# The up projection of two of four feed-forward pieces by seven half-size products

### Which function is being tuned?

```python
h = rmsnorm(x, norm1_g)
p = einsum('bsd,de->bse', h, w_in)            # b_gate, c_gate, xc, u, v: 512 columns each
y_a = b_gate * causal_depthwise_conv(c_gate * xc, conv_w)
y_b = u * spatial_gating(layernorm(v), gmlp_ws, gmlp_bs)
y = concatenate([rmsnorm(y_a), rmsnorm(y_b)])
x = x + einsum('bse,ed->bsd', y, w_out)
h2 = rmsnorm(x, norm2_g)
a = relu(einsum('bsd,df->bsf', h2, w_up))     # 1024 -> 4096
x = x + einsum('bsf,fd->bsd', a * a, w_down)  # 4096 -> 1024
return rmsnorm(x, final_g)
```

### Which lines change?

In pieces 1 and 2 of each group the up projection of both tiles is now done by seven half-size products too. For this HT is rewritten with normed values (gain and root), VectorE makes four sums of HT blocks per group, and in the first group it makes sums of w_up blocks, which are stored and read back as those of w_down are. A product that several outputs share is accumulated in one PSUM bank, step by step; between the steps ScalarE copies the partial sum to SBUF, and VectorE adds it to another product. VectorE forms relu(z) * z for two quarters of the output, ScalarE Relu and Square for the other two. Piece 0 of tile b is taken out of PSUM by ScalarE alone (Relu, Square). The order of products and of additions in the down projection changes, the statistics of norm2 come earlier, and the final norm of tile b of a group moves into the mixing of the next group.

```diff
+FASTU = {(g, p) for g in range(NGRP) for p in (1, 2)}
 MATS = ("B11", "B21", "T1", "T2", "T3", "B22", "T4")
...
+            def product(up, g, p, step, mat, j, rhs, ready, bank=None, held=()):
+                ps, done = take((up + step, g, p, j), bank, held)
+                for k in range(4):
+                    ready(k)
+                    wait_w(g, (up + mat, p), k)
+                    ins = e.matmul(ps[:, :], lhsT=weight(g, (up + mat, p), k, 128 * j), rhs=rhs(k),
+                                   start=bank is None and k == 0, stop=k == 3, skip_group_check=True)
+                ins.then_inc(done, 1)
+            def fast_up(g, p, stats=()):
...
+                for u, pair in enumerate(((0, 1), (2, 3))):
+                    for j in pair:
+                        product("u", g, p, "P1", "B11", j, lambda k: HT[:, 0, k, :], scaled(0, 0))
+                        product("u", g, p, "P2", "B21", j, lambda k: HT[:, 0, 4 + k, :], scaled(0, 4))
+                    for j in pair:
+                        product("u", g, p, "P6", "T2", j, s_rhs("S2"), summed("S2"), at("P1", j))
+                    if u in stats:
+                        stats[u]()
+                    for j in pair:
+                        product("u", g, p, "P5", "T1", j, s_rhs("S1"), summed("S1"))
+                        product("u", g, p, "P7", "T3", j, s_rhs("S3"), summed("S3"), at("P1", j))
+                    for j in pair:
+                        product("u", g, p, "P4", "T4", j, lambda k: HT[:, 1, 4 + k, :], scaled(1, 4), at("P1", j))
+                        product("u", g, p, "P3", "B22", j, s_rhs("S4"), summed("S4"), at("P5", j))
             def fast_down(g, p):
 
                 a, b = 2 * g, 2 * g + 1
...
                 for pair in ((0, 1), (2, 3)):
-                    q.wait_ge(s_at[0], at_value(a, p, 7))
                     for j in pair:
-                        product("P1", "B11", j, lambda k: ATY[:, k, :])
-                        product("P2", "B21", j, lambda k: ATY[:, 4 + k, :])
+                        product("", g, p, "P1", "B11", j, lambda k: ATY[:, k, :], acts("11"))
                     for j in pair:
-                        product("P5", "T1", j, lambda k: SM[:, k, :], None, (3, 6))
-                        product("P6", "T2", j, lambda k: SM[:, 4 + k, :], U["P1", g, p, j][0], (4, 7))
+                        product("", g, p, "P2", "B21", j, lambda k: ATY[:, 4 + k, :], acts("12"), None,
+                                [at("P1", i) for i in range(pair[1] + 1)])
+                for pair in ((0, 1), (2, 3)):
                     for j in pair:
-                        product("P7", "T3", j, lambda k: SM[:, 8 + k, :], U["P1", g, p, j][0], (1, 2))
-                        product("P3", "B22", j, lambda k: SM[:, 12 + k, :], U["P5", g, p, j][0], (5, 8))
-                    q.wait_ge(s_at[1], at_value(b, p, 7))
+                        product("", g, p, "P5", "T1", j, lambda k: SM[:, k, :], summed("S1"), None,
+                                [at("P1", i) for i in range(j - j % 2, 4)])
+                        product("", g, p, "P6", "T2", j, lambda k: SM[:, 4 + k, :], summed("S2"), at("P1", j))
                     for j in pair:
-                        product("P4", "T4", j, lambda k: ATY[:, 12 + k, :], U["P1", g, p, j][0])
+                        product("", g, p, "P7", "T3", j, lambda k: SM[:, 8 + k, :], summed("S3"), at("P1", j))
+                        product("", g, p, "P3", "B22", j, lambda k: SM[:, 12 + k, :], summed("S4"), at("P5", j))
+                    for j in pair:
+                        product("", g, p, "P4", "T4", j, lambda k: ATY[:, 12 + k, :], acts("22"), at("P1", j))
 
...
+                out_proj(b, {6: lambda: stat("n2", a)}, 6)
+                up(a, 0, {3: lambda: stat("n2", b)})
+                up(b, 0)
+                fast_down(g, 0)
+                fast_up(g, 1)
+                fast_down(g, 1)
+                fast_up(g, 2)
+                fast_down(g, 2)
+                up(a, 3)
...
+            def scale_ht(m):
+                hm, g = m % 2, m // 2
+                for k in range(8):
+                    q.wait_ge(s_rsf, m + 1)
+                    landed(("up", m, 0, 7) if hm == 0 else ("U", m, 3))
+                    read_before(("out", m, k))
+                    e.scalar_tensor_tensor(out=HT[:, hm, k, :], in0=X[m % 3][:, k, :], scalar=pcol(G2, k),
+                                           in1=RSF[hm][:, :], op0=ALU.mult, op1=ALU.mult).then_inc(s_hs[hm], 1)
+                    yield
+            def sum_ht(g, what):
+                for name, h in what:
+                    lo, hi = 2 * h, 2 * h + 2
...
+                    a11, a12, a21, a22 = (HT[:, i // 2, 4 * (i % 2) + lo:4 * (i % 2) + hi, :] for i in range(4))
+                    if name == "S1":
+                        in0, in1, op = a21, a22, ALU.add
+                    elif name == "S2":
...
+                        in0, in1, op = us("S1", h), a11, ALU.subtract
+                    elif name == "S3":
+                        in0, in1, op = a11, a21, ALU.subtract
+                    else:
...
+                        in0, in1, op = a12, us("S2", h), ALU.subtract
+                    e.tensor_tensor(out=us(name, h), in0=in0, in1=in1, op=op).then_inc(s_us, 1)
+                    yield
+            def fast_up(g, p, work=(), n=0):
+                base = quad_base(g, p)
+                def add(key, part, home, j):
+                    ps, done = landed((key, g, p, j))
+                    read_before((part, g, p, j))
+                    e.tensor_tensor(out=home[:, :], in0=ps[:, :], in1=home[:, :], op=ALU.add).then_inc(done, 1)
+                def finish(key, quad, home, j):
+                    read_before((key, g, p, j))
...
+                    e.scalar_tensor_tensor(out=ATY[:, j + 4 * (quad == "12"), :], in0=home[:, :], scalar=0.0,
+                                           in1=home[:, :], op0=ALU.max, op1=ALU.mult).then_inc(s_c[quad], 1)
+                for u, pair in enumerate(((0, 1), (2, 3))):
+                    for j in pair:
+                        add("uP2", "uP1", RL[j % 2], j)
+                        finish("uP2", "11", RL[j % 2], j)
+                    if u == 1:
+                        sum_acts(g, p, SM_FAST[0:4])
+                    step(work, n)
+                    for j in pair:
+                        add("uP5", "uP7", RSF[j % 2], j)
+                    step(work, n)
+                    for j in pair:
+                        add("uP3", "uP6", RL[2 + j % 2], j)
+                        finish("uP3", "12", RL[2 + j % 2], j)
...
+            def acts_behind(g, ts):
+                work = itertools.chain(scale_ht(2 * g), sum_ht(g, US_ORDER))
+                step(work, 4)
+                step(ts, 1)
+                step(work, 4)
+                step(ts, 1)
+                sum_acts(g, 0, SM_PLAIN[0:1])
+                step(work, 2)
+                step(ts, 1)
+                sum_acts(g, 0, SM_PLAIN[1:2])
+                step(work, 2)
+                step(ts, 1)
+                sum_acts(g, 0, SM_PLAIN[2:5])
...
+                return work
+            def fast_down(g, p, work=(), n=0):
                 a, b = 2 * g, 2 * g + 1
-                first = True
-                for pair in ((0, 1), (2, 3)):
+                late = SM_FAST[4:8] if (g, p) in FASTU else SM_PLAIN[5:8]
+                for u, pair in enumerate(((0, 1), (2, 3))):
                     for j in pair:
                         add_x(("P1", g, p, j), a, j)
-                        if first:
-                            sum_acts(g, p, (("S1", 1), ("S2", 1)))
-                            first = False
+                    sum_acts(g, p, late[2 * u:2 * u + 2])
+                    for j in pair:
                         add_x(("P2", g, p, j), a, j)
+                for u, pair in enumerate(((0, 1), (2, 3))):
                     for j in pair:
                         add_x(("P5", g, p, j), b, 4 + j)
                         add_x(("P6", g, p, j), a, 4 + j)
-                        if j == 0:
-                            sum_acts(g, p, (("S4", 1),))
+                        step(work, n)
                     for j in pair:
                         add_x(("P7", g, p, j), b, 4 + j)
                         add_x(("P3", g, p, j), a, 4 + j)
+                        step(work, n)
                     for j in pair:
                         add_x(("P4", g, p, j), b, j)
+                        step(work, n)
 
...
+                none = iter(())
+                work = itertools.chain(adds("n2", a), adds("n2", b))
+                step(work, 4)
+                for dc in range(8):
+                    add_x(("out", b, dc), b, dc)
+                    step(work, (1, 1, 1, 0, 0, 1, 1, 1)[dc])
+                up(a, 0, itertools.chain(work, scale_ht(b)), 0, (2, 2, 0, 3, 2, 2, 1, 0))
+                left = acts_behind(g, sum_weights("", 0) if g == 0 else none)
```

(188 more changed lines are left out.)

262 lines of the change are left out of this document (142 added, 120 removed).

### What did one profiled run look like?

One profiled execution on the slowest core, in us unless ns is written; L12 is line 12 of the kernel. 1 busy time (PEld: TensorE's weight loads), 2 busy tenths in 40 slices (PEclk: granted clock), 3 DMA queues, 4 the chain that ended last, 5 costly groups with the idle time before them and its releaser, 6 DMA issues.

```text
span 1313.2 us, 20481 instructions; the slowest of 8 cores (1307.9 to 1313.2 us)
## 1 busy us (share of the span) xinstructions
PE 1280.9 (98%) x6359; PEld 588.6 (45%) x6359; DVE 946.5 (72%) x1600; ACT 514.2 (39%) x935; POOL 144.4 (11%) x213
## 2 busy tenths in 40 slices
PE   7899999999999999999999999999999999999997
PEld 5444444444444444444444444444444444444445
DVE  3687777686487877777647977687665787777856
ACT  4424602216364552131646472402346546131133
POOL 1200010120101101111010101120100010201000
PEclk9999999999999999999999999999999999999999
DMA  8992578784744457399293642669748163658203
GB/s 204 159 151 46 109 110 199 116 145 77 183 75 61 101 105 136 81 225 145 65 195 59 126 71 67 111 132 227 123 96 162 33 129 65 123 119 170 56 0 129
DMA packets 84616, 153.78 MB, mean 117 GB/s; under 512 B 4896, under 2 KB 41376, under 8 KB 84512
## 3 DMA queue, kind: packets, MB, share of 16 engines
q0 software_dynamic: 70672, 109.59, 50.0%
q1 hardware_dynamic: 13264, 40.80, 9.8%
q10 hardware_dynamic: 576, 2.10, 0.6%
HBM read 220.10 MB, written 23.07 MB: 185 GB/s over the span
## 4 chain that ended last, share of the span: by engine, by line
PE 79%; DVE 8%; issue 7%; ACT 4%; DMA 2%; DVEq 0%; SPq 0%; ACTq 0%
PE PS L468 33%; PE PS L500 21%; PE PS L338 21%; PE PS L383 2%; DMA X<-xT 2%; DVE YS L825 1%; DVE RL L798 1%; DVE RL L886 1%; DVE ATY L722 1%; ACT ATY L1378 1%; DVE SACC L706 1%; DVE Z L809 1%; DVE YS L838 0%; PE PS L347 0%; ACT SQF L1291 0%
## 5 line engine op out<-in xcount | busy, mean ns | idle before, releaser
L468 PE MATMUL PS<-HT,RING 128*128 128x512 bf16 x2048 | 447.7, 379 | 0.0
L902 DVE TENSOR_TENSOR X<-PS,X 128x512 f32<-128x512 f32 x456 | 306.9, 689 | 94.2 <-PE PS L338 55.6
L1409 ACT ACTIVATE ATY<-RL 128x512 bf16<-128x512 f32 x256 | 157.8, 627 | 480.6 <-DVE RL L924 480.3
L468 PEld LDWEIGHTS PS<-HT,RING 128*128 128x128 bf16 x2048 | 200.3, 98 | 241.0
L924 DVE SCALAR_TENSOR_TENSOR RL<-PS,RSF 128x512 f32<-128x512 f32 x256 | 175.7, 690 | 148.0 <-PE PS L468 118.1
L338 PE MATMUL PS<-HT,RING 128*128 128x512 bf16 x1024 | 230.8, 381 | 7.8 <-DVE YS L838 5.2
L338 PE MATMUL PS<-ATY,RING 128*128 128x512 bf16 (+1 forms) x1088 | 226.3, 366 | 1.5 <-DVE ATY L722 1.5
L500 PE MATMUL PS<-YS,RING 128*128 128x512 bf16 x768 | 172.0, 379 | 4.5 <-DVE X L902 3.0
L338 PEld LDWEIGHTS PS<-ATY,RING 128*128 128x128 bf16 x1088 | 105.9, 98 | 116.0 <-issue 3.7
L338 PEld LDWEIGHTS PS<-HT,RING 128*128 128x128 bf16 x1024 | 97.5, 98 | 124.8 <-issue 11.3
L500 PE MATMUL PS<-ATY,RING 128*128 128x512 bf16 x576 | 130.2, 379 | 0.0
(11 more groups left out here) (122 smaller groups left out, 720.7 us busy)
## 6 DMA issues: line engine op xcount, KB each, us to landing
RING<-w_up POOLq DMA_DIRECT2D x64, 512.0 KB, 12.1
RING<-w_down POOLq DMA_DIRECT2D x55, 512.0 KB, 9.1
RING<-tsum POOLq DMA_DIRECT2D x36, 512.0 KB, 9.1
X<-xT SPq DMA_DIRECT2D x32, 512.0 KB, 13.7
RING<-w_in POOLq DMA_DIRECT2D x32, 512.0 KB, 13.4
oT<-X SPq DMA_DIRECT2D x28, 512.0 KB, 6.6
RING<-w_out POOLq DMA_DIRECT2D x16, 512.0 KB, 23.6
tsum<-RING SPq DMA_DIRECT2D x12, 512.0 KB, 4.2
```

Of the source, the lines that this page charges most:

```text
L468: ins = e.matmul(ps[:, :], lhsT=weight(m // 2, ("up", p), k, fc * 128), rhs=HT[:, hm, k, :], start=k == 0, stop=k == 7)
L902: e.tensor_tensor(out=X[m % 3][:, dc, :], in0=ps[:, :], in1=X[m % 3][:, dc, :], op=ALU.add).then_inc(done, 1)
L1409: e.activation(out=ATY[:, hm * 8 + fc, :], in_=RL[r % 4][:, :], func=AF.Square).then_inc(s_at[hm], 1)
```

### How long did it take before?

| what | value |
|---|---|
| time, median of 3 | 1315.24 us (1313.96 to 1315.59) |
| profiled execution, its own time | 1314.8 us |
| its span on the slowest core | 1313.2 us |
| TensorE busy | 1280.9 us (98%) |
| VectorE busy | 946.5 us (72%) |
| ScalarE busy | 514.2 us (39%) |
| granted TensorE clock, by core | 0.995 to 0.998 |
| chain that ended last, shares | TensorE 79%, VectorE 8%, issue 7%, ScalarE 4%, DMA 2% |
| ring transfers of w_up, w_down, weight sums | 64, 55 and 36 of 512 KB |

### What did the forecast say?

TensorE was taken to bound the kernel, so removed matmuls count almost fully if VectorE and ScalarE follow. 1315.2 - 24 + 5 + 2 + 2 = 1300 us, range 1288 to 1313; faster 0.80, within 0.2% 0.07, slower 0.13.

### Did it help?

About level: a run takes 0.42% less time than it did.

The changed kernel takes 1309.81 us (median) against 1315.59 us for the kernel before, timed beside it: a ratio of 0.9958, 95% interval 0.9943 to 0.9973. It is faster by 5.8 us; forecast were 15 us. (Executions in which the clock of a whole die was low are left out of the ratio.)

A forecast was written before the change was run, and what follows sets the result against it.

The forecast's parts named there:

- the charge for the first group: First group's down products: VectorE's adds and sums take 30.3 and 27.5 us against TensorE's 24.7; charged 5 us.
- Removed matmuls: Up projection, two pieces in four groups: 128 matmuls become 112, saving 3.0 us per place, 24 us in all.
- ScalarE's copies between partial sums: Copies before TensorE may reuse a bank: 4 us stall in eight places, 32 us, ending at 1332 us; slower overall 0.13.
- HT of tile b hanging on the root: Second tile's HT waits for a root, started earlier, for which VectorE waited 3.9 us before; charged 2 us in four groups.
- The final scale moved into the mixing: Mixing stretch, where VectorE has 7.8 us free of 50: costs 2 us in three groups together.

### Why was the prediction wrong?

The direction was right and the size was not: 1300 us was forecast, in a range of 1288 to 1313 that holds the measured 1309.8 us, but a gain of 15 us was forecast and 5.8 us came.

The main cause of the missing 10 us is a late transfer in the first group. The last block of w_up for the second piece that takes the new up projection landed 28.4 us after its issue on the slowest core. VectorE waited 9.3 us for it and its neighbour, to make sums of weight blocks, and as it takes its instructions in order, the additions to X that free PSUM banks waited too. TensorE stood 8.5 us, and then ran for some time at half clock. With the load of the third X tile (2 MB) moved out of that stretch, and no work taken from any engine, this block landed 8.5 to 17.7 us after its issue on the eight cores (19.9 to 30.0 without the move), TensorE's wait fell to 1.5 us on each, and the kernel took 1299.0 us, 10.8 us less. The stores of sums that begin in that stretch kept their times (to 0.1 us on the core read), so it was the X load that made the blocks late. The time of a kernel is that of its slowest core: on the three cores where the block came in time, the changed kernel's span was already 1294 to 1296 us.

The step that failed is the charge for the first group. The prediction named it "the dangerous place" and charged 5 us, by adding up VectorE's instructions in two stages of down products (30.3 and 27.5 us of adds and sums, each against 24.7 us of products). For the work itself this was about right, as far as the waits tell: with X moved, TensorE still waits 3.2 and 1.5 us for additions to X in these stages, against 0.8 and none in the kernel before. What failed is that a sum of weight blocks was priced by how long it runs (1.37 us; it runs 1.21 us), not by when its inputs land. No term stood for the transfers, and what was so put at nothing cost 10.8 us. The profile before gave a hint at most: the DMA engines were at 0.83 from 200 to 250 us in the first group, but at 0.75 and 0.85 in the two such stretches from 850 to 950 us too. What could be read from the change itself is that it puts eight more stores of sums into the first group (20 in place of 12), and makes VectorE, which cannot pass on to other work, the first reader of the w_up blocks there. Moving the four sums behind the last additions, with X moved too, took TensorE's 1.5 us down to 0.2 to 0.4 us; the kernel took 1297.6 us, which is within the scatter of 1299.0 us.

The other steps, one by one:

- Removed matmuls: 3.0 us was forecast for each of eight places (two pieces in each of four groups). A piece whose up and down projections both go by seven products takes 48.6 us in a middle group, where it took 52.4 us: 3.8 us, or 30 us over eight if all were like it. The down products too became tighter in their new order (24.4 us, from 24.7).
- ScalarE's copies between partial sums, named as the strongest way to a slower kernel (4 us in each of eight places): they cost nearly nothing. TensorE's waits on the slowest core name no copy of a partial sum at all.
- HT of tile b hanging on the root (2 us in four groups together): no wait of TensorE for HT shows in the feed-forward pieces. What TensorE does wait for is the sum of squares in front of the earlier statistic, 0.96 us in a middle group.
- The final scale moved into the mixing (2 us over three groups): from the second group to the end TensorE waits 3.9 us for ScalarE's step that frees the banks of v and 3.7 us for sums of squares, against none and 1.2 us before, so 6.4 us in all for this and the point above, where 4 were charged together. The 2.2 us that it waited there for additions to X before are gone, which leaves 4.2 us. No run was made to tell the two apart.
- The sum of these: with the late transfer removed the kernel takes 1299.0 us, where 1300 had been forecast without a term for it. This match is luck in part: the saving was put too low (24 for about 30 us), and so were the costs beside the transfer (9 for some 13 us, which is the 30 less the 17 us that were gained), and the errors nearly cancel. The waits named here come to about 8 of the 13 us; the rest is not accounted for.

On the clock: TensorE's granted clock was 1.00 from 225 to 230 us, then the engine stood for 5.35 us, and from 235 to 245 us the clock was 0.50, its lower level of 1.2 GHz; after a second gap of 2.91 us four matmuls took 1.87 us in place of 1.03. The Trainium skill, "TensorE: Matmul & The Clock Gate", Part 1, says that a gate passes half of TensorE's pulses when the engine has not been busy. The trace agrees. What that cost can be estimated from two cores: core 2 began the first up product 4.6 us later than core 1 and the second group 14.5 us later, so it lost 9.9 us on it; 5.7 us of that is the longer wait (8.5 against 2.8 us), which leaves about 4 us to the clock.

On the transfers: the block issued at 211.84 us landed 17 us later than with X moved, though the four parts of the X load, issued from 194.8 to 196.1 us on another queue, had all landed by 221.1 us, 19 us before it. Two earlier w_up blocks on its own queue, issued at 192.3 and 194.5 us, had taken 19.0 and 31.1 us (12.5 and 14.2 with X moved). So the delay seems to have been handed on from block to block along the queue; that is read from landing times and no run tested it. The Trainium skill, "DMA: Bandwidth & Descriptors", "Queues, rings and completion order", says that a DMA engine goes round among the queues that have work, a packet at a time. This fits a load on one queue slowing blocks on another, but no run here showed the order of the packets.

Not settled: why the block came in time on three cores of the profiled execution (20 to 21 us) and late on five (27 to 30 us), with X loaded on all eight.

### What carries over to other kernels?

When a change gives an in-order engine an instruction that reads a transfer, ask when the transfer lands and what stands behind that instruction, not only how long it runs: work that frees the bottleneck's buffers must not queue behind a load that may be late. Look for what else is in flight in that stretch, and move bulk loads that are not needed yet out of it; here this helped although the DMA engines stayed as busy. And look at all cores: the spread that grew from 5 to 14 us was the mark of a wait that some cores had and others had not, and the slowest core sets the time.

### What did the runs show of the hardware?

A transfer of 512 KB, of a kind whose median in the changed kernel was 8.9 us, took 28.4 us to land when a 2 MB load had been issued some 16 us ahead of it on another queue, and 11.3 us, at the same issue time within 0.2 us, when it had not. The DMA engines were as busy in both cases (0.99), so busy share alone does not tell the two apart. And waits of 8.5 us in all on TensorE cost, by an estimate from two cores, about 4 us more through the clock after the work had come back.
